# Output-gate projection: the last three token tiles run through the weight units together

**Profile.** One profiled execution on the slowest core, in us unless ns is written; L12 is line 12 of the kernel. 1 busy time (PEld: TensorE's weight loads), 2 busy tenths in 40 slices (PEclk: granted clock), 3 DMA queues, 4 the chain that ended last, 5 costly groups with the idle time before them and its releaser, 6 DMA issues.

```text
span 1398.1 us, 22494 instructions; the slowest of 8 cores (1392.6 to 1398.1 us)
## 1 busy us (share of the span) xinstructions
PE 1316.2 (94%) x7564; PEld 687.1 (49%) x7564; DVE 683.8 (49%) x1250; ACT 495.6 (35%) x1094; POOL 113.1 (8%) x212
## 2 busy tenths in 40 slices
PE   1589999999899999899999999999999999999997
PEld 1245445444555555454445554555555445555443
DVE  2588676445566567633233337932223552222486
ACT  2577274423455455411212116951111001111233
POOL 2001001010000000111111110020000011000000
PEclk9689999999999999999999999999999999999999
DMA  9837313032222222374443559052231007221222
GB/s 205 191 121 187 56 16 66 11 61 57 38 39 39 35 43 42 65 107 60 69 69 54 76 76 269 19 83 39 31 46 31 0 12 101 33 45 31 61 113 105
DMA packets 60811, 98.01 MB, mean 70 GB/s; under 512 B 22710, under 2 KB 25670, under 8 KB 60700
## 3 DMA queue, kind: packets, MB, share of 16 engines
q0 software_dynamic: 29840, 54.06, 26.2%
q1 hardware_dynamic: 30860, 42.52, 10.0%
HBM read 136.04 MB, written 10.25 MB: 105 GB/s over the span
## 4 chain that ended last, share of the span: by engine, by line
PE 72%; ACT 9%; DVE 8%; issue 6%; DMA 5%; DVEq 0%; ACTq 0%; POOL 0%; POOLq 0%; SPq 0%
PE psum L477 70%; ACT sb_arena L460 5%; DVE sb_arena L463 3%; DMA sb_wring<-wfm 3%; ACT sb_tmpB L460 2%; PE psum L480 2%; DVE sb_arena L471 2%; DVE sb_tmpB L471 1%; DMA sb_wring<-w_in 1%; ACT sb_rstd L460 1%; DVE sb_arena L727 1%; DMA sb_arena<-xm 1%; DVE sb_arena L467 0%; DVE sb_arena L474 0%; DVEq L171 0%
## 5 line engine op out<-in xcount | busy, mean ns | idle before, releaser
L477 PE MATMUL psum<-sb_arena,sb_wring 128*128 128x384 bf16 (+4 forms) x4480 | 836.3, 345 | 16.9 <-DVE sb_arena L474 11.6
L477 PEld LDWEIGHTS psum<-sb_arena,sb_wring 128*128 128x128 bf16 x4480 | 431.3, 98 | 396.6 <-issue 54.3
L477 PE MATMUL psum<-sb_wring,sb_arena 128*128 128x512 bf16 (+2 forms) x1596 | 349.3, 377 | 2.8 <-DMA sb_wring<-w_in 1.8
L460 ACT ACTIVATE sb_tmpB<-psum 128x384 f32<-128x384 f32 (+1 forms) x264 | 139.6, 532 | 593.7 <-PE psum L477 567.2
L463 DVE TENSOR_TENSOR sb_arena<-psum,sb_tmpB 128x384 bf16<-128x384 f32 (+5 forms) x238 | 137.0, 580 | 302.1 <-PE psum L477 282.9
L477 PEld LDWEIGHTS psum<-sb_wring,sb_arena 128*128 128x128 bf16 (+1 forms) x1596 | 155.8, 99 | 181.8 <-issue 5.7
L446 POOL DMA_DIRECT2D sb_wring<-wfm x144 | 77.8, 546 | 852.9 <-PE psum L477 737.4
L463 DVE TENSOR_TENSOR sb_tmpB<-psum,sb_tmpB 128x384 f32<-128x384 f32 (+2 forms) x80 | 47.8, 598 | 166.4 <-PE psum L477 166.2
L460 ACT ACTIVATE sb_arena<-sb_arena 128x1024 bf16<-128x1024 f32 (+3 forms) x64 | 68.2, 1067 | 78.8 <-DVE sb_arena L463 63.1
L460 ACT ACTIVATE sb_arena<-psum 128x256 bf16<-128x256 f32 (+7 forms) x151 | 73.7, 500 | 59.5 <-PE psum L477 35.2
L463 DVE TENSOR_TENSOR sb_arena<-psum,sb_arena 128x512 f32<-128x512 f32 (+2 forms) x106 | 72.7, 686 | 35.8 <-PE psum L477 35.6
(11 more groups left out here) (100 smaller groups left out, 548.5 us busy)
## 6 DMA issues: line engine op xcount, KB each, us to landing
sb_wring<-wfm POOLq DMA_DIRECT2D x144, 256.0 KB, 6.8
sb_arena<-xm SPq DMA_DIRECT2D x29, 512.0 KB, 10.0
sb_arena<-xp SPq DMA_DIRECT2D x16, 512.0 KB, 15.4
ym<-sb_arena SPq DMA_DIRECT2D x16, 512.0 KB, 2.6
sb_wring<-w_ffn_out POOLq DMA_DIRECT2D x22, 256.0 KB, 4.7
sb_wring<-w_in POOLq DMA_DIRECT2D x16, 256.0 KB, 10.1
sb_wring<-w_mod POOLq DMA_DIRECT2D x16, 256.0 KB, 7.0
sb_wring<-w_o POOLq DMA_DIRECT2D x8, 256.0 KB, 9.3
```

Source lines behind the costliest of these rows:

```text
L460: return P.op("act", lambda e: e.activation(out=out, in_=in_, func=func, **kw), reads=reads, writes=writes)
L477: return P.op("pe", lambda e: e.matmul(out, lhsT=lhsT, rhs=rhs, start=start, stop=stop), reads=reads, writes=writes)
```

**Old kernel.**

| what | value |
|---|---|
| median time | 1403.17 us |
| lowest time | 1401.9 us |
| profiled execution: its own time | 1399.6 us |
| profiled execution: span of the slowest core | 1398.1 us |
| TensorE (PE) busy | 1316.2 us, 94% |
| VectorE (DVE) busy | 683.8 us, 49% |
| ScalarE (ACT) busy | 495.6 us, 35% |
| GpSimd (POOL) busy | 113.1 us, 8% |
| chain that ended last, TensorE's share | 72% |
| chain, loads from `w_in` into the ring | 1% |

**Computes.**

```python
z = h @ w_in
q, k, v, g, a, cb, cc, ch, ga, gb = jnp.split(z, list(np.cumsum(IN_SIZES)[:-1]), axis=-1)
...
S_new, o = gla_recurrence(q, k, v, la, S0.astype(jnp.float32))
o = o * lax.rsqrt(jnp.mean(o * o, axis=-1, keepdims=True) + EPS) * gla_norm_g.astype(jnp.float32)
o = o.reshape(Bn, L, GLA_VAL).astype(h.dtype) * jax.nn.silu(g)
```

**Change tried.** Tiles 0 to 13 are computed as before. Tiles 14, 15 and 16 are computed together: the loop over the eight weight units is outermost, and within a unit the three tiles and their two halves follow, each into a bank of its own. The Silu and the product of these six halves come after all 48 matmuls. Every matmul, activation and product is the same as before in shape and number.

```diff
         def g_gen(wg):
+            NL = 14
+            bl = {}
             for t in range(17):
                 c0, R = tile_cols(t)
                 g_ = TGRP[t]
+                if t == NL:
+
+                    for k in range(KT):
+                        for t_ in range(NL, 17):
+                            c_, R_ = tile_cols(t_)
+                            for hf in range(2):
+                                if k == 0:
+                                    bl[t_, hf] = newbank()
+                                b = bl[t_, hf]
+                                mm(psf(b)[0:R_, :], hT[:, k, c_:c_ + R_], wg[k].row(hf * 512, 512), k == 0, k == KT - 1, [r_hT[k][TGRP[t_]], wg[k].reg], [r_ps[b]])
                 for hf in range(2):
-                    b = newbank()
+                    b = bl[t, hf] if t >= NL else newbank()
                     for k in range(KT):
-                        mm(psf(b)[0:R, :], hT[:, k, c0:c0 + R], wg[k].row(hf * 512, 512), k == 0, k == KT - 1, [r_hT[k][g_], wg[k].reg], [r_ps[b]])
+                        if t < NL:
+                            mm(psf(b)[0:R, :], hT[:, k, c0:c0 + R], wg[k].row(hf * 512, 512), k == 0, k == KT - 1, [r_hT[k][g_], wg[k].reg], [r_ps[b]])
```

**Estimate beforehand.** TensorE was taken as busy nearly without a break where the change acts, and for nearly all that follows. A 1.85 us wait plus up to 3 us of clock, likeliest near 4.5 us saved, gave 1398.5 us, range 1393.5 to 1403.

**After the run.** The edit hardly moved the run time (-0.23%).

The median time went from 1402.54 to 1398.04 us, 12 runs each. The ratio of the changed kernel to the kernel before is 0.9977, with a 95% interval of 0.9966 to 0.9988; that is 3.2 us (1.7 to 4.8 us). The ratio leaves out runs in which one die was slowed, which the medians contain. The profiled execution took 1397.75 us, its slowest core (core 7) 1396.2 us.

The account below looks back on a forecast made before the run.

Parts of the forecast that it names:

- The wait: Before the last four matmuls of `pre_final_b`: TensorE's idle time of 1.85 us goes, because the six `wv` loads land earlier.
- a wait of 1.59 us for VectorE: After the 1.85 us idle time in `pre_final_b`: TensorE's wait of 1.59 us for VectorE stays.
- The clock: Behind the two gaps: clock averaging 0.78 over 15.5 us, worth some 3 us; kept up in about six cases of ten.
- The term that was missing: Output gate: no instruction added or removed, the last 48 matmuls taken as about 10 us; no cost forecast for their order.
- The danger that was named: First convolution step: may stall on six banks awaiting ScalarE, some 3.5 us with VectorE products; if the clock falls, about 1407 us.
- the piece of 66.68 us: Where the change acts: called the output-gate stage, one TensorE piece with 318 recorded matmuls, about 0.21 us each.

**Why the prediction was right, and which term it missed.**

The forecast was a small gain, 1398.5 us, from two terms: a wait of TensorE for weights that goes, and a fall of its clock behind that wait which goes in most cases. The measured 1398.04 us and the ratio of 0.9977, 3.2 us less, agree with the direction and the size. The main cause of the gain is that six weight loads of the value projection start 10.0 to 2.4 us ahead of the convolution, where they used to start about at its beginning, because the gate now frees its weight slots one by one. TensorE's wait for them, 2.25 us in the median of the cores, is gone on all eight. With the new order kept and the same loads held until the last gate matmul, the kernel took 0.27% longer than before the change, against 0.23% less with them early: about 7 us from the start of the loads alone (the six, and two convolution loads queued behind them).

- The wait. Forecast was 1.85 us, read on the slowest core; the step that uses these weights, `pre_final_b`, with the gap behind it became 2.01 us shorter there and 2.53 us in the median. The gap behind it, a wait of 1.59 us for VectorE on that core, stayed as foreseen.
- The clock. Up to 3 us were forecast, at six chances in ten. All eight cores kept 1.00 after the change, and the stretch behind the gap, the first attention tile, went from 11.11 us at a mean clock of 0.73 to 8.25 us on the slowest core, 2.86 us; in the median it was 2.04 us, since the clock was down for less time on most other cores and on one not at all. The Trainium skill, in "TensorE: Matmul & The Clock Gate", section "The HAM clock gate", says that the gate has two states, 1.2 GHz for an idle and 2.4 GHz for a busy array. The trace shows both: in the kernel before, after the idle times of 1.85 and 1.59 us, the clock was 0.50 of 2.4 GHz from 314.7 to 320 us; ahead of 312.5 us it was 1.00.
- The term that was missing. The prediction said that no instruction is added or removed and took the last 48 matmuls to last as long as before, about 10 us. The gate became 1.57 us longer on every core. The last tile has 64 rows, and with the weight unit outermost every unit goes from 128 to 64 columns of stationary data and back: 16 such changes where there were 2, at 0.11 us each. With the three tiles all full and the short tile done alone, the gate was back at 67.04 us and the kernel took 1394.77 us, 0.46% under the kernel before. So the sum of the two gains, 4.9 us on the slowest core, was right, and a third of it was paid back in the order of the shapes; the forecast gain of about 4.5 us lay near the large end of the measured 1.7 to 4.8 us.
- Luck. The time itself was hit to half a microsecond, in part by luck. The forecast took its gain of about 4.5 us from 1403.17 us, the median of three runs, while the ratio puts the kernel before at about 1401.3 us (1398.04 / 0.9977). A start 1.9 us too high and a gain 1.3 us too large nearly cancelled.
- The danger that was named, six banks waiting together for ScalarE, did no harm. ScalarE worked them off, with the first convolution bank, in one go of 3.44 us and VectorE in 4.27 us, but the convolution steps took 12.13 us as before.
- One reading was loose: the piece of 66.68 us was called the output-gate stage; it begins with 48 matmuls of the stages before, most of them the end of the key projection. Nothing in the sum hung on it.

What stays open is what makes the clock fall. With early loads it stayed up on all 16 cores of two kernels, the changed one and that with three full tiles; with late loads it fell on 15 of 16, in the kernel before and in the one with the loads held back. But the length of the wait alone does not decide it. In the kernel before, a core with 1.28 us of wait kept it and cores with 1.60 us and more lost it; with twelve matmuls that nobody reads put into the wait, a core with 0.15 us of it left lost the clock and one with 1.80 us kept it. What the clock alone is worth at the end of the kernel was therefore not shown by itself: the kernel with the filled wait took as long as the one before (ratio 1.0005, 0.9996 to 1.0015), and only the stretch behind the wait shows the 2 us, on the cores that kept the clock.

**What to carry to other kernels.**

When the next stage's weights go into the slots of the present one, let the last few tiles run unit by unit, so that the slots come free one after another; here three tiles, in six PSUM banks, gave the first load a lead of 10 us. Put tiles of equal shape into that group and do the odd one alone before it, since a reorder that adds no instruction can still cost by the sequence of shapes. And price a short TensorE wait by the granted clock behind it as well as by its length.

**What the runs showed of the hardware.**

- A change of the weights (the stationary operand) between 128 and 64 columns costs TensorE time here: the weight loads start after 0.41 to 0.42 us of idle time, and each change costs 0.11 us, about the length of one load, while loads of one width keep the spacing of the matmuls (17 in 3.55 us). The Trainium skill, in "TensorE: Matmul & The Clock Gate", section "Weight-path perf modes", says that the fast weight load is on when the number of weights is 128 and the type is not FP32. By that rule the loads of 128 columns here are fast ones and those of 64 are not. The trace shows no shorter load for half the columns: in the kernel before, a load of 64 columns took 110 ns in the mean of 16, one of 128 columns 98 ns. Whether the change between the two ways of loading is what the 0.11 us pays for was not tried.
- An idle time of TensorE of 1.59 us, its wait for VectorE, stood in the trace of the changed kernel on every core without a fall of the clock.
- Held to the same point of the program, the six loads of `w_in` were not equally quick on the eight cores: TensorE's waits for them ran from 1.99 to 7.03 us in the kernel with the loads held back.
